# Mixer front of a three-block model: two score buffers, gated states behind later tiles, residual by token halves, overflow tables behind the first pick

### What is the reference?

```python
mod = silu(c) @ ada_w + ada_b
sh1, sc1, g1, sh2, sc2, g2 = split(mod, 6)
h = rms_norm(x, norm1_g) * (1 + sc1) + sh1
proj = h @ w_in
o_a = diff_attention(...)   # 4 heads, two softmaxes each: w = p0 - lam * p1
o_b = moba_attention(...)   # 256 tokens: one causal block, 4 heads
o_c = gla(...)              # chunks of 64: state = decay * state + k^T v
#   o_c = rms_norm(o, out_gain) * silu(r)
o_d = rg_lru(...)           # convolution, gates, scan
x = x + g1 * (concat(o_a, o_b, o_c, o_d) @ w_out)
h = rms_norm(x, norm2_g) * (1 + sc2) + sh2
logits = h @ router_w + router_b          # top 4 of 32 experts
# expert e: hu = h @ w_up[e] + b_up[e]; clipped swiglu; @ w_down[e] + b_down[e]
x = x + g2 * sum_of_gated_experts
```

### What does the change do?

Of the norms, each strip of `uT` now has its own count, ScalarE writes half of the strips, and TensorE waits strip by strip. The second and third token tiles stand around the gated state product; the gated output stands behind the first scores, and its mean behind the eighth ada slice of the attention. Scores, row maxima and sums have two buffers each, and the scores of a round are made and read one round ahead. The last tile of `w_out` reports after its first token half, and residual and norm follow by halves. The block count and the turned gates come right behind the scan; the remaining overflow tables are made in a function of their own, behind the selection for the first block. Buffers move where that needs it (`OG`, `OG2` for the gated output; bank 2 for the first feature tile).

```diff
-        def mix_u_act(act, n, gain):
+        def mix_u_act(act, n, gain, shift=None):
             for k in (2, 3, 6, 7):
                 src = turned(act, n, k)
-                nc.scalar.activation(uT[:, k, :], src, ACT.Identity, bias=zero, scale=gain(k)).then_inc(sem("u_bank57"), 1)
-
-        def mix_u_dve(dve, n, gain):
+                nc.scalar.activation(uT[:, k, :], src, ACT.Identity, bias=shift(k) if shift else zero,
+                                     scale=gain(k)).then_inc(sem("u_bank57"), 1)
+
+        def mix_u_dve(dve, n, gain, shift=None):
             for k in (0, 1, 4, 5):
                 src = turned(dve, n, k)
-                nc.vector.tensor_scalar(uT[:, k, :], src, gain(k), None, ALU.mult).then_inc(sem("u_bank46"), 1)
-
+                if shift:
+                    ins = nc.vector.tensor_scalar(uT[:, k, :], src, gain(k), shift(k), ALU.mult, ALU.add)
+                else:
+                    ins = nc.vector.tensor_scalar(uT[:, k, :], src, gain(k), None, ALU.mult)
+                ins.then_inc(sem("u_bank46"), 1)
+
+        def u_strip(pe, i, k):
+
+            pe.wait_ge(sem("u_bank57" if k & 2 else "u_bank46"), i * 4 + k // 4 * 2 + k % 2 + 1)
...
         def win1_pe(pe):
-            pe.wait_ge(sem("u_ready"), 1)
-            feature(pe, 0, 6)
+            feature(pe, 0, 2, lambda k: u_strip(pe, 0, k))
...
             feature(pe, 7, 4)
             pe.wait_ge(sem("gla_step"), 2)
             token(pe, 0, 7)
+            pe.wait_ge(sem("qk_rms"), 2)
+            token(pe, 1, 0)
             pe.wait_ge(sem("v_tok"), 1)
             pe.wait_ge(sem("gla_step"), 3)
             pe.wait_ge(sem("act_gates"), 1)
@@ -841,8 +831,9 @@
                                            KDT[r, c // 2, 32 * h:32 * h + 32],
                                            V_tok[r, 2, c // 2, 64 * h:64 * h + 64], start=True, stop=True)
             ins.then_inc(sem("gla_mm"), 1)
-            pe.wait_ge(sem("qk_rms"), 2)
-            token(pe, 1, 0)
+            token(pe, 2, 1)
+
+        def gla_out_pe(pe):
             pe.wait_ge(sem("gla_step"), 4)
             pe.wait_ge(sem("act_gates"), 2)
             for hp in range(2):
@@ -858,12 +849,13 @@
                                            SBD[:, c - 1, 2 * hp:2 * hp + 2, :].rearrange("p h e -> p (h e)"),
                                            QE[:, 0, cs], start=False, stop=(c == NCK - 1), skip_group_check=True)
             ins.then_inc(sem("gla_mm"), 1)
-            token(pe, 2, 1)
             pe.wait_ge(sem("gla_mm"), 6)
...
+
+        def gla_mean_pe(pe):
             pe.wait_ge(sem("heads_out_squares"), 1)
             for t in range(2):
...
-                ins = nc.tensor.matmul(bank(5, 2, TOK)[:, t, :], mean64[:], OC2[:, t, :], start=True, stop=True)
+                ins = nc.tensor.matmul(bank(7, 2, TOK)[:, t, :], mean64[:], OG2[:, t, :], start=True, stop=True)
             ins.then_inc(sem("heads_out_mean"), 1)
...
             v_token(dve, 0, 7, 2)
             gla_states_dve(dve)
             v_token(dve, 1, 0, 0)
+            v_token(dve, 2, 1, 1)
+
+        def gla_out_dve(dve):
             dve.wait_ge(sem("gla_mm"), 6)
             for j in range(2):
-                ins = v.tensor_copy(OC[:, j, :], bank((4, 7)[j], TOK))
+                ins = nc.vector.tensor_copy(OG[:, j, :], bank((4, 7)[j], TOK))
             ins.then_inc(sem("heads_out_raw"), 1)
-            v_token(dve, 2, 1, 1)
...
             scores(0)
+            gla_out_pe(pe)
+            pe.wait_ge(sem("scores_read"), 1)
+            scores(1)
             for r in range(3):
+                if r == 1:
+                    pe.wait_ge(sem("heads_out_rms"), 1)
                 for n, ks in SLICES_OF[r]:
                     for k in ks:
                         mod_slice(pe, T_ADA2 + KT * n + k, 6 + n, k)
-                if r < 2:
-                    pe.wait_ge(sem("scores_read"), r + 1)
-                    scores(r + 1)
-                else:
+                if r == 0:
+                    gla_mean_pe(pe)
+                    pe.wait_ge(sem("scores_read"), 2)
+                    scores(2)
+                elif r == 2:
                     pe.wait_ge(sem("mod_rows"), 2)
                 pe.wait_ge(sem("probs"), r + 1)
                 for hh in range(len(HEADS_OF[r])):
                     m = hh * (2 if r < 2 else 1)
                     for part in range(3):
                         i = 3 * hh + part
-                        ins = nc.tensor.transpose(bank(4 + i // 4, 4, P)[:, i % 4, :], S[:, m, P * part:P * part + P],
+                        ins = nc.tensor.transpose(bank(4 + i // 4, 4, P)[:, i % 4, :],
+                                                  S_of[r % 2][:, m, P * part:P * part + P],
...
         def attention_dve(dve):
-            for r in range(3):
+            def read(r):
+                S, mx = S_of[r % 2], mx_of[r % 2]
                 dve.wait_ge(sem("scores"), r + 1)
+                if r == 2:
+                    dve.wait_ge(sem("probs_turned"), 1)
...
-                nc.vector.tensor_scalar(nmx, mx, -scale, None, ALU.mult).then_inc(sem("row_max"), 1)
+                nc.vector.tensor_scalar(nmx_of[r % 2], mx, -scale, None, ALU.mult).then_inc(sem("row_max"), 1)
+
+            read(0)
+            gla_out_dve(dve)
+            for r in range(3):
+                S, sums = S_of[r % 2], sums_of[r % 2]
                 if r == 0:
-                    gla_norm_dve(dve)
+                    read(1)
                 dve.wait_ge(sem("exps"), r + 1)
                 nc.vector.reciprocal(sums, sums)
                 dve.drain()
...
+                if r == 0:
+                    read(2)
+                    gla_norm_dve(dve)
...
         def attention_act(act):
             for r in range(3):
+                S, nmx, sums = S_of[r % 2], nmx_of[r % 2], sums_of[r % 2]
...
-                if r:
+                if r == 0:
+                    gla_norm_act(act)
+                else:
                     mod_rows_copy(act, r, 5 + r, T_ADA2 + KT * (r - 1))
...
             for n in range(1, 4):
-                token_tile(pe, T_WOUT1 + n, 0,
-                           [bank(2 * t + n // 2, 2, W)[:, n % 2, :] for t in range(TT)], yT)
+                landed(pe, T_WOUT1 + n, 0)
+                w = wcols(T_WOUT1 + n)
+                for t in range(TT):
+                    for k in range(KT):
+                        ins = nc.tensor.matmul(bank(2 * t + n // 2, 2, W)[:, n % 2, :], yT[:, k, t * P:(t + 1) * P],
+                                               w[:, k, :], start=(k == 0), stop=(k == KT - 1))
+                    if n == 3 and t == 0:
+                        ins.then_inc(sem("y1_half"), 1)
+                ins.then_inc(w_used, 1)
...
-        def wout1_dve(dve, half):
-
-            nc.vector.tensor_tensor(xn, y_ps, gmod[:, half, :].unsqueeze(1).to_broadcast([P, TT, D]), ALU.mult)
-            dve.drain()
-            nc.vector.tensor_tensor(x[:], x[:], xn, ALU.add).then_inc(sem("x_new"), 1)
+        def wout1_dve(dve):
+
+            for t in range(TT):
+                if t:
+                    multiplied(dve, T_WOUT1 + 3, 0)
+                else:
+                    dve.wait_ge(sem("y1_half"), 1)
+                nc.vector.tensor_tensor(xn[:, t, :], y_ps[:, t, :], gmod[:, 0, :], ALU.mult)
+                dve.drain()
+                nc.vector.tensor_tensor(x[:, t, :], x[:, t, :], xn[:, t, :], ALU.add).then_inc(
+                    sem(("x_half", "x_new")[t]), 1)
...
             nc.vector.tensor_tensor_scan(more[:, 1, :], R[:, 4, 0, :], more[:, 0, :], 0.0, ALU.mult, ALU.add)
             dve.drain()
+            nc.vector.tensor_scalar(more[:, 3, 0:1], more[:, 1, NE - 1:NE], float(NE), None, ALU.add)
+            dve.drain()
+            nc.vector.tensor_copy(itmp[:, P + 3:P + 4], more[:, 3, 0:1]).then_inc(sem("blocks"), 1)
+            dve.wait_ge(sem("router_mm"), 3)
+            nc.vector.tensor_copy(gT[0:NE, :], bank(2, TOK)[0:NE, :]).then_inc(sem("router_step"), 1)
+
+        def overflow_dve(dve):
+
             until = more[:, 1, :].unsqueeze(1).to_broadcast([P, OVER, NE])
             each = iota_t[:, 0:OVER].unsqueeze(2).to_broadcast([P, OVER, NE])
             nc.vector.tensor_tensor(past, until, each, ALU.is_le)
...
             choose(slice(0, 1))
             choose_bias(slice(0, 1))
+            overflow_dve(dve)
             with dve.Fori(0, blocks) as b:
```

More of the change, by code:

```diff
@@ L303, in sp_program @@
             blocks = blocks_of(sp)
+            sp.wait_ge(sem("blocks"), 2)
             with sp.If(blocks > NE):
@@ L349, in build, with pre_norm_act @@
         zero = small[:, 253:254]
-        def pre_norm_act(act, n):
-            act.wait_ge(sem("x_new"), n + 1)
+        def pre_norm_act(act):
+            act.wait_ge(sem("x_new"), 1)
             for t in range(TT):
@@ L358, in pre_norm_act, with pre_norm_dve @@
                 sem("x_rms"), 1)
-        def pre_norm_dve(dve, n):
-            dve.wait_ge(sem("x_rms"), n + 1)
```

(80 more changed lines are left out.)

4 lines of the change are left out of this document (1 added, 3 removed).

### Where does the old version spend its time?

One profiled execution on the slowest core, in us unless ns is written; L12 is line 12 of the kernel. 1 busy time (PEld: TensorE's weight loads), 2 busy tenths in 40 slices (PEclk: granted clock), 3 DMA queues, 4 the chain that ended last, 5 costly groups with the idle time before them and its releaser, 6 DMA issues. The chain is left out here.

```text
span 3045.8 us, 46060 instructions
## 1 busy us (share of the span) xinstructions
PE 2831.9 (93%) x18389; PEld 2072.7 (68%) x18389; DVE 1221.8 (40%) x1620; ACT 948.1 (31%) x1200; POOL 67.4 (2%) x130
## 2 busy tenths in 40 slices
PE   7877999999999999999899999899799899998898
PEld 4654444343434333399888988799799789888897
DVE  2544111111111111164574736544544764555544
ACT  2211111111111111153422555444443333462443
POOL 3001000000000000010000000100100000000000
PEclk9986999999999999999999999899899999999999
DMA  7483999999999999975333624455565345335452
GB/s 268 153 317 113 409 419 417 419 417 418 418 418 418 417 418 417 406 232 182 124 119 113 193 93 137 140 180 165 164 213 179 91 124 158 120 111 166 159 192 71
DMA packets 321671, 737.71 MB, mean 242 GB/s; under 512 B 14200, under 2 KB 234928, under 8 KB 283648
## 3 DMA queue, kind: packets, MB, share of 16 engines
q1 hardware_dynamic: 316768, 726.71, 64.9%
q0 software_dynamic: 4768, 9.12, 1.3%
HBM read 734.73 MB, written 1.05 MB: 242 GB/s over the span
## 5 line engine op out<-in xcount | busy, mean ns | idle before, releaser
L1438 PE MATMUL ps<-u_upper,w_lower 128*128 128x256 f32 x1984 | 524.5, 284 | 0.8 <-DVEq L2335 0.8
L480 PE MATMUL ps<-arena,ring 128*128 128x256 f32 x2304 | 513.3, 383 | 4.3 <-DVE arena L384 4.3
L480 PEld LDWEIGHTS ps<-arena,ring 128*128 128x128 f32 x2304 | 439.5, 192 | 65.6 <-DVE arena L384 4.4
L1438 PE MATMUL ps<-u_upper,w_upper 128*128 128x256 f32 x1408 | 402.0, 286 | 3.2 <-DVE u_lower L1834 3.2
L1438 PE MATMUL ps<-u_lower,w_upper 128*128 128x256 f32 x1408 | 400.9, 285 | 0.0
L1828 DVE TENSOR_TENSOR w_lower<-ring,w_upper 128x2048 fp32r<-128x2048 f32 x128 | 293.3, 2292 | 215.9 <-ACT w_upper L1793 215.9
L1475 PE MATMUL ps<-arena 128*64 128x512 f32 x1632 | 365.9, 599 | 13.9 <-DMA arena<-in_exp_w_up 13.9
L1438 PEld LDWEIGHTS ps<-u_upper,w_lower 128*128 128x128 f32 x1984 | 369.2, 193 | 1.6 <-DVEq L2335 1.6
L1590 DVE TENSOR_SCALAR arena<-ps 128x512 f32<-128x512 f32 x34 | 23.5, 692 | 789.9 <-PE ps L1475 789.9
L1793 ACT ACTIVATE w_upper<-ring 128x2048 fp32r<-128x2048 f32 x128 | 244.6, 1911 | 195.8 <-PE ps L1438 195.7
L1475 PEld LDWEIGHTS ps<-arena 128*64 128x64 f32 x1632 | 110.4, 137 | 252.1 <-issue 197.9
(11 more groups left out here) (583 smaller groups left out, 3436.2 us busy)
## 6 DMA issues: line engine op xcount, KB each, us to landing
arena<-in_exp_w_up SPq DMA_DIRECT2D x204, 1024.0 KB, 20.2
ring<-in_exp_w_down SPq DMA_DIRECT2D x136, 1024.0 KB, 22.4
ring<-in_w_in SPq DMA_DIRECT2D x75, 1024.0 KB, 5.8
ring<-in_exp_w_up SPq DMA_DIRECT2D x68, 1024.0 KB, 24.1
ring<-in_ffn_w_gate SPq DMA_DIRECT2D x44, 1024.0 KB, 5.5
ring<-in_ffn_w_up SPq DMA_DIRECT2D x44, 1024.0 KB, 5.4
ring<-in_ffn_w_down SPq DMA_DIRECT2D x44, 1024.0 KB, 4.8
ring<-in_ada_w SPq DMA_DIRECT2D x24, 1024.0 KB, 11.1
```

The lines of the kernel that those rows point to most:

```text
L480: ins = nc.tensor.matmul(bank(b, 2, TOK)[:, m, :], w[:, k, m * P:(m + 1) * P], rhs[:, k, :], start=(k == 0 and (part is None or (part == 0 ...
L1438: ins = nc.tensor.matmul(out_, w_ if w_is_lhs else x_, x_ if w_is_lhs else w_, start=start and n == 0, stop=stop and n == 2, skip_group_ch ...
```

### How fast was the old version?

| what | value |
|---|---|
| time, median of 3 runs | 3052.09 us (3050.87 to 3056.59) |
| profiled execution, its own time | 3047.45 us |
| profiled execution, span | 3045.8 us |
| TensorE matmul busy | 2831.9 us (93%) |
| VectorE busy | 1221.8 us (40%) |
| ScalarE busy | 948.1 us (31%) |
| HBM read | 734.73 MB, 242 GB/s over the span |

### Did it help?

Faster: a run takes 1.1% less time than it did.

The kernel after takes 3019.43 us, the median of four runs (3015.45 to 3020.49), against 3053.88 us for the kernel before, timed beside it in four runs (3050.87 to 3056.59): a ratio of 0.9886, with a 95% interval of 0.987 to 0.9901. That is 34.45 us less. The profiled execution of after has a span of 3018.1 us, that of before 3045.8 us.

The account below looks back on a forecast made before the run. TensorE's waits on short VectorE and ScalarE chains were taken to bound the front, and memory's pace the experts. Terms summing to 35 us, plus 5 us for the clock, gave 3012 us, 8 in 10 between 2996 and 3028.

Parts of the forecast that it names:

- the first projection would start 3.5 us earlier: First projection starts behind single strips shared by ScalarE and VectorE, not all eight: some 3.5 of 4.3 us go.
- the token tile in front of the gated state product: Second token tile moves ahead of the gated state product and fills TensorE's 5.7 us wait there.
- the second score buffer: In the attention, one round's reading and exponentials run beside the next; the last round's 6.7 us wait should go.
- the rounds: Attention rounds: about 1 us more of the short waits goes.
- the first term: The first projection's earlier start behind single strips: some 3.5 of 4.3 us.
- residual and second norm by halves and strips: Residual by halves and second norm's strips: waits of 8.4 and 3.8 us cut to about 4, saving 8 us.
- the 12.4 us before the bias product: Overflow tables made behind the first pick, under bias product and pick: about 10 of the 12.4 us go.
- from the clock, around the router: Granted clock 0.50 around the router; with less idle time some may run at full level: 5 us, an estimate.
- ScalarE might stand at the gated mean: Slower-end case: ScalarE waits behind eight DMA-paced ada slices, stretching attention rounds, about 3060 us; slower given 0.03.
- The sum for the front: Terms 3.5 + 5.7 + 6.7 + 1 + 8 + 10 = 35 us, plus 5 us for the clock.
- the end follow almost one for one: Experts stream at memory's pace once the first frees a slot, so the front's gain reaches the end almost fully.

### Why was the prediction right, and what it missed?

The prediction was 3012 us in a range of 2996 to 3028, which is the 3052.09 us known then less 40; the kernel took 3019.43 us, 34.45 us less than the kernel before, and 3012.86 us when it was timed a second time, 39.3 us less. The main cause of the gain is the removal of TensorE's waits on short VectorE and ScalarE chains in the front, ahead of a stream that then runs at its own pace: the first expert starts 40.1 us earlier (279.8 to 239.7 us), the expert loop takes 978.4 us before and 979.1 us after, and a kernel with the whole change, in which the overflow tables are made four times ahead of the turned gates until the first expert starts at 283.8 us, takes 3052.97 us, ratio 1.0001 (0.9991 to 1.0012) to before.

Point by point, with the place in the trace and the run that undid the part:

- That the first projection would start 3.5 us earlier, behind single strips: it starts 4.0 us earlier, 3.1 of it from its own wait (1.2 instead of 4.3 us). No run undid this alone.
- That the token tile in front of the gated state product, the second score buffer and the rounds would give 5.7, 6.7 and 1 us, 13.4 in all: the product behind the rounds starts 16.9 us earlier, 12.9 us net of the first term. With the token tile put back, the 5.7 us wait returned and the first expert started 8.2 us later (1.3 of it from before that wait). With one score buffer, a wait of 6.16 us returned and the first expert started 8.8 us later.
- That residual and second norm by halves and strips would give 8 us: from the last `w_out` product to the router's first it takes 6.73 instead of 15.85 us, which is 9.1. With residual and root over both halves (the strips kept), the wait was 8.4 us instead of 3.5, and the first expert started 6.7 us later (1.0 of it from before that place).
- That 10 of the 12.4 us before the bias product would go: from the router's first product to the bias product it takes 14.1 instead of 25.3 us, 11.2 less. Of these, 2.5 are the shorter first product and belong to the clock; the waits give 8.7, since a new one of 1.4 us stands in front of the router's counting product. With the tables back in front, the wait was 13.0 us instead of 2.0.
- That some 5 us would come from the clock, around the router: no row stood behind the size, and that it fits is luck. The router's first product takes 4.49 instead of 7.04 us, at a granted clock of 0.85 instead of 0.50; the rest of the router still stands at 0.50. As much came from a place that was not named: behind the rounds, from the product with V to the last `w_out` tile, it takes 36.9 us instead of 39.7, with a clock of 1.00 instead of 0.63 in the first products. Together that is 5.3 us. In the runs that brought a wait back, the same effect appears with the other sign: a 5.7 us wait made the two token tiles behind it 2.05 us longer (16.03 instead of 13.98).
- That ScalarE might stand at the gated mean behind eight ada slices and stretch the rounds: it does stand there, for 5.06 us, but its exponentials for the second round are done by 147.9 us, before VectorE comes to that round's sums at 154.4 us. What delays the second round is VectorE's own work, the third round's scores and the gated norm: TensorE waits 3.1 us for it there, instead of 1.0 before. From the first scores to the product behind the rounds it takes 40.4 us instead of 43.0, with the gated output now inside.

The sum for the front was thus 40 us and came out as 40.1. What the prediction missed is the size of the scatter behind the front. It let the end follow almost one for one; in the first series 34.45 of the 40.1 us came through, in the second 39.3, and that the second median meets the forecast within 1 us is luck. Behind the experts nothing was changed, and the stretch from their last product to the end took 1755.6 us in the profile of before and 1767.4 us in that of after. It is TensorE's busy time that differs, at a different granted clock. In all eight profiles TensorE stands idle for 99.8 to 101.0 us of that stretch, while it is busy for 1652.4 to 1668.9 us with the same products. In the same program, profiled twice, the stretch took 1767.4 and 1759.5 us with the experts' last product at 1250.7 us in both, and within one execution the same mixer took 470.1 us in the first layer and 464.4 us in the second, with 445.75 and 440.13 us of TensorE's busy time for the same 3494 instructions. In that execution the clock is 0.66 and 1.00 around the same pause in the two layers. The Trainium skill (TensorE: Matmul & The Clock Gate, Part 1) says that the window of the monitor behind the gate is free-running and does not restart with a kernel, so that the same kernel can show more or less work at the lower level. The trace agrees in that the same work ran at either level; that the place of the window is the reason, no run here shows.

The times of one kernel spread over 10 to 13 us (3008.78 to 3021.52 for after, 3047.27 to 3056.95 for before beside it). For after the spread goes with the clock: the mean granted clock is 0.975 in the shortest of the five runs and 0.969 in the two longest; for before the order is looser. Single parts of 7 to 12 us in the front show in medians of four runs only in part, or not at all: against 3019.43 and 3012.86 us for after, the median was 3018.96 us with residual and root over both halves, 3019.53 with the token tile put back, 3021.50 with the tables in front and 3025.39 with one score buffer. For those parts the position of the first expert is the evidence, not the time.

What stays open: whether after falls into the longer stretches more often than before does. Of the seven profiles of kernels with the change, three have stretches of 1767.1 to 1768.7 us, one of 1759.5, and three of 1753.1 to 1757.3; of before there is one, with 1755.6. The first four runs of after lie within about 5 us of each other, and the kernel with the tables made four times, whose first expert starts 4.0 us later than that of before, takes only 0.6 us longer than before (3052.97 against 3052.38). So the change does not force the longer stretches; a leaning of some 5 us is not excluded.

### What carries over to other kernels?

Where a long stream at a fixed pace follows a front full of short chains, read the front by the start of the stream: here, what the matrix engine's waits put on that start came back at the end, within the scatter, whatever their share of the span. Look for what an in-order engine does between the last input of a hand-over and the hand-over itself, and move everything behind it that the receiver does not need; here a table that nobody wanted for another 32 blocks cost 11 us of waiting. And test such parts by the position of a later instruction in the trace, since the total may scatter by more than the part is worth.

### What did the runs show of the hardware that was not expected?

A wait of TensorE can cost more than its length. With the token tile put back behind the gated state product, the 5.7 us wait ahead of that product made the first scores 7.9 us later, net of 1.3 us that were there before it, and with one score buffer the 6.16 us wait of the third round made the first expert 8.8 us later; behind both, TensorE worked at a lower clock (0.86 instead of 1.00, and 0.50 instead of 1.00). Where the clock is down on either side of the wait, the cost is the length: with the overflow tables made ahead of the turned gates again, TensorE waits 11.0 us longer for the bias product of the gates, and from that product's start to the first expert it takes 14.9 us at 0.50, as it does without that wait.

Being busy again does not bring the clock back at once. In after, two windows of the first expert; from 240.84 us on TensorE runs the same products of its up-slices in both:

```profile
240.00:244.00 4.00, 4.00 (x10) 1.20 (x11) 0.52 (x3) 0.94 (x1) 0.00 (x0) 0.50 0.00 0
244.00:248.00 4.00, 4.00 (x20) 1.35 (x18) 0.00 (x0) 0.00 (x0) 0.00 (x0) 0.93 0.50 174
```

From 224.80 us on TensorE had worked, on the bias product, the pick and the first up-slices, with one wait of 0.7 us, and still stood at 0.50, which is 1.2 GHz; it rose to the full level only inside the second window. In all eight profiles the rise came 18 to 21 us after the start of that bias product, before and after the change. All eight have the same work in that stretch, so they do not show what brought the clock back.
